# A two-block transformer kernel on one core: first weight blocks paired behind a norm, transfers and subtractions moved, dummy products at five norms

### What is the reference?

```python
def rmsnorm(x, g):
    xf = x.astype(jnp.float32)
    y = xf * lax.rsqrt(jnp.mean(xf * xf, axis=-1, keepdims=True) + EPS)
    return (y * g.astype(jnp.float32)).astype(x.dtype)

for l in range(DEPTH):                      # first model
    xn = rmsnorm(x, norm_mix[l])
    x = x + (even_mixer if l % 2 == 0 else odd_mixer)(xn, ...)
    x = x + memory_cross_attention(rmsnorm(x, norm_mem_q[l]), rmsnorm(mem, norm_mem_kv[l]), ...)
    h = rmsnorm(x, norm_ffn[l])
    x = x + (swiglu if l % 2 == 0 else moe_swiglu)(h, ...)
x = rmsnorm(x, norm_final)
for l in range(DEPTH):                      # second model
    h = rms_norm(x, norm1_w[l]) * (1.0 + sc1) + sh1
    x = x + g1 * hybrid_mixer(h, w_in[l], w_out[l], ...)
    h = rms_norm(x, norm2_w[l]) * (1.0 + sc2) + sh2
    x = x + g2 * conv_ffn(h, w_gate[l], w_val[l], conv_w[l], conv_b[l], w_down[l])
return rms_norm(x, final_norm_w)
```

### Which lines change?

- Two blocks at once: behind norms 0, 3, 4, 8, 9, 10 and 11 the first two weight blocks are multiplied together. For each 128 features of x, PE does the four products of both blocks with the high part, then for each the two with the low part (`two_blocks`).
- Start: x is loaded first, then only the constants that norm 0 needs, then the first two weight quarters in transfers of 512 KB with semaphores of their own; the rest follows. The square-root table is loaded ahead of the squares.
- Order on ACT and DVE: at the norms, weight rounding (`prep`) and weight subtraction (`low`) that stood between the root and the splitting of x stand behind it; in the feed-forward part and the mixers some are moved or restricted.
- The spread of norm 1 is issued in the middle of a projection instead of ahead of it.
- At norms 3, 4, 9, 10 and 11 PE issues fp32 products of 256 columns whose result is overwritten: two ahead of the wait for the sums, one ahead of the wait for the reciprocal, two behind the spread (`keep_busy`).

```diff
@@ -55,11 +55,12 @@
 _at = 0
-for _name, _n in (("ident", P), ("flip", P), ("before", P), ("ones", P), ("iota", PASSES * CAP), ("tri", NE * NE),
-                  ("chunk_mask", 2 * P), ("eps", 1)):
+for _name, _n in (("ident", P), ("ones", P), ("eps", 1), ("flip", P), ("before", P), ("iota", PASSES * CAP), ("tri", NE * NE),
+                  ("chunk_mask", 2 * P)):
     CONST[_name] = (_at, _n)
...
 NCONST = _at
+NFIRST = CONST["flip"][0]
 EARLY = {"causal": (0, 2 * S), "w_s": (512, 512), "b_s": (1024, 512), "pick": (1536, 512)}
@@ -304,6 +305,9 @@
         const_in = sem("const_in")
+        const_late_in = sem("const_late_in")
+        cols_in = sem("cols_in")
+        first_in = [sem(f"first_in{i}") for i in range(2)]
         early_in = sem("early_in")
@@ -394,14 +398,17 @@
         Q_MOE = first_quarter[units[U_MOE]]
+        EXPOSED = (3, 4, 9, 10, 11)
...
         G.plan("spread0", 1)
-        for k, n in (("f.q", 4), ("f.f", 1), ("f.k", 4), ("line", 1), ("f.S", 4), ("nrm1", 1), ("f.v", 2), ("spread1", 1), ("f.u", 4),
+        for k, n in (("f.q", 4), ("f.f", 1), ("f.k", 4), ("line", 1), ("f.S", 4), ("nrm1", 1), ("f.v", 2), ("f.u", 2), ("spread1", 1), ("f.u2", 2),
                      ("f.vv", 2), ("f.pT", 4), ("f.gm", 4), ("f.pv", 4), ("f.res", 8)):
             G.plan(k, n)
+        for n in range(2):
+            G.at["f.u", 2 + n] = G.at["f.u2", n]
@@ -551,9 +558,15 @@
             sp.dma_start(xT[:, 0:4, :], w["xT"][:, 0:4, :]).then_inc(x_in[0], 16)
-            sp.dma_start(const[:, :], w["const"]).then_inc(const_in, 16)
             sp.dma_start(xT[:, 4:8, :], w["xT"][:, 4:8, :]).then_inc(x_in[1], 16)
-            sp.dma_start(cols[:, :], w["cols"]).then_inc(const_in, 16)
+            sp.dma_start(const[:, 0:NFIRST], w["const"][:, 0:NFIRST]).then_inc(const_in, 16)
+            for k in range(2):
+                a = slice(1024 * k, 1024 * (k + 1))
+                sp.dma_start(ring[slot_of(0)][:, a], w["stream"][0, :, a]).then_inc(first_in[k], 16)
+            sp.dma_start(cols[:, :], w["cols"]).then_inc(cols_in, 16)
+            sp.dma_start(ring[slot_of(0)][:, 2048:4096], w["stream"][0, :, 2048:4096]).then_inc(w_full[slot_of(0)], 16)
+            sp.sem_inc(w_full[slot_of(0)], 16)
+            sp.dma_start(const[:, NFIRST:], w["const"][:, NFIRST:]).then_inc(const_late_in, 16)
@@ -592,14 +605,13 @@
-            load(0)
             sp.dma_start(zs(7), w["w_f"].rearrange("p kb c -> p (kb c)")).then_inc(wf_in, 16)
             load(1)
+            sp.dma_start(zs(10)[0:32, 0:SPAN], w["onehot"]).then_inc(hot_in, 16)
             sp.dma_start(mhat[:, :, :], w["memT"]).then_inc(mem_in, 16)
...
                 load(i)
-            sp.dma_start(zs(10)[0:32, 0:SPAN], w["onehot"]).then_inc(hot_in, 16)
             sp.dma_start(lmask[:, :], w["lmask"]).then_inc(lmask_in, 16)
@@ -663,6 +675,22 @@
+            def two_blocks(dsts, ws, x_hi, x_lo, have_hi, have_lo, one_bank=False):
+
+                for kb in range(KB):
+                    a = slice(kb * P, (kb + 1) * P)
+                    have_hi(kb)
+                    for n in range(2):
+                        hi, lo = ws[n]
+                        pe.matmul(dsts[n], hi[:, a], x_hi(kb), start=(kb == 0 and not (one_bank and n)), stop=False,
+                                  skip_group_check=one_bank)
+                        pe.matmul(dsts[n], lo[:, a], x_hi(kb), start=False, stop=False, skip_group_check=one_bank)
+                for kb in range(KB):
+                    have_lo(kb)
+                    done = [pe.matmul(dsts[n], ws[n][0][:, kb * P:(kb + 1) * P], x_lo(kb), start=False, stop=(kb == KB - 1),
+                                      skip_group_check=one_bank) for n in range(2)]
+                return done
+
             ready = lambda kb: None
@@ -672,8 +700,15 @@
-            def proj_f(nm, j, key, x_hi=xh, x_lo=xl, have=(ready, ready), order=range(KB), between=None):
-                for m in range(4):
+            def proj_f(nm, j, key, x_hi=xh, x_lo=xl, have=(ready, ready), order=range(KB), between=None, paired=False):
+                if paired:
+                    ws = [weights(nm, j, m) for m in range(2)]
+                    for m in range(2):
+                        G.wait_free(pe, key, 4 * j + m)
+                    done = two_blocks([bank[G.bank(key, 4 * j + m)][:, 0:S] for m in range(2)], ws, x_hi, x_lo, *have)
+                    for m in range(2):
+                        G.filled(done[m], key, 4 * j + m)
+                for m in range(2 if paired else 0, 4):
                     if between:
@@ -725,10 +760,17 @@
+            def keep_busy(key, n):
+
+                for _ in range(n):
+                    pe.matmul(bank[G.bank(key)][:, 0:S], ident, const[:, 0:S], start=True, stop=True)
+
             def norm_sums(i):
...
                 G.wait_free(pe, key)
+                if i in EXPOSED:
+                    keep_busy(key, 2)
                 W(pe, "sqa", i)
@@ -742,11 +784,16 @@
                 G.wait_free(pe, key)
+                if i in EXPOSED:
+                    keep_busy(key, 1)
                 W(pe, "rc", i)
...
                 G.filled(mm, key)
+                if i in EXPOSED:
+                    G.wait_drained(pe, f"nrm{i}")
+                    keep_busy(f"nrm{i}", 2)
@@ -799,13 +846,19 @@
                     for f in range(2):
+                        if j == 0 and f == 0:
+                            ws = [weights(f"ffn{i}.gu", 0, g) for g in range(2)]
+                            G.wait_free(pe, key, 0)
+                            done = two_blocks([bank[G.bank(key, 0)][:, g * S:(g + 1) * S] for g in range(2)], ws, xh, xl,
+                                              have_hi, have_lo, one_bank=True)
+                            used(done[0], f"ffn{i}.gu", 0, 0)
+                            G.filled(done[1], key, 0)
+                            continue
                         for g in range(2):
...
                                 G.wait_free(pe, key, f)
-                            start = j == 0 and f == 0 and g == 0
-                            mm = block_products(bank[G.bank(key, f)][:, g * S:(g + 1) * S], hi, lo, xh, xl,
-                                                have_hi if start else ready, have_lo if start else ready)
+                            mm = block_products(bank[G.bank(key, f)][:, g * S:(g + 1) * S], hi, lo, xh, xl, ready, ready)
                             used(mm, f"ffn{i}.gu", j, 2 * f + g)
@@ -834,9 +887,9 @@
-            pe.wait_ge(const_in, 32)
+            pe.wait_ge(const_in, 16)
             norm(0)
-            proj_f("f.q", 0, "f.q", have=split_ready("f"))
+            proj_f("f.q", 0, "f.q", have=split_ready("f"), paired=True)
             G.wait_free(pe, "f.f")
@@ -845,6 +898,8 @@
             pe.wait_ge(hot_in, 16)
+            pe.wait_ge(cols_in, 16)
+            pe.wait_ge(const_late_in, 16)
             G.wait_free(pe, "line")
@@ -864,8 +919,7 @@
             proj_t("f.v", 0)
-            norm_spread(1)
-            proj_f("f.u", 0, "f.u")
+            proj_f("f.u", 0, "f.u", between=lambda m: norm_spread(1) if m == 2 else None)
             proj_t("f.vv", 0)
@@ -936,7 +990,7 @@
             norm(4)
-            proj_f("o.q", 0, "o.q", have=split_ready("o"))
+            proj_f("o.q", 0, "o.q", have=split_ready("o"), paired=True)
             proj_f("o.k", 0, "o.k")
@@ -1113,7 +1167,7 @@
                 rq, rk, rv, hq, kk, hi = fm(zs(0)), fm(zs(1)), zs(2), fm(zs(4)), fm(zs(8)), zs(6)
-                proj_f(f"b{l}.hf", 0, f"b{l}.hf", have=split_ready(f"b{l}"))
+                proj_f(f"b{l}.hf", 0, f"b{l}.hf", have=split_ready(f"b{l}"), paired=True)
                 proj_f(f"b{l}.hq", 0, f"b{l}.hq")
@@ -1218,7 +1272,9 @@
                     nm, j, q = quarters[Q]
-                    if q == 0:
+                    if Q < 2:
+                        act.wait_ge(first_in[Q], 16)
+                    elif q == 0 or Q == 2:
                         wait_unit(act, unit_no[nm, j])
@@ -1298,12 +1354,15 @@
+            act.wait_ge(x_in[0], 16)
+            link(act, act.activation(early_root, xT[:, 0, 0:1], ACT.Sqrt, scale=0.0, bias=1.0), "ac")
             squares(0)
-            prep(1)
-            act.wait_ge(const_in, 32)
+            prep(2)
+            act.wait_ge(const_in, 16)
             root(0)
             split_x(0)
-            prep(3)
+            prep(2)
+            act.wait_ge(cols_in, 16)
             act.wait_ge(wf_in, 16)
@@ -1386,8 +1445,8 @@
                 root(ni)
+                split_x(ni, base)
                 prep()
-                split_x(ni, base)
                 l = i - 1
@@ -1438,8 +1497,8 @@
             root(4)
+            split_x(4)
             prep(2)
-            split_x(4)
             for h in range(4):
@@ -1542,9 +1601,8 @@
                     root(10)
-                prep(2 if l else 0)
                 split_x(8 + 2 * l, 48 * l)
-                prep(2 if l == 0 else 0)
+                prep(2)
```

(42 more changed lines are left out.)

### What did one profiled run look like?

How to read it: one execution, slowest core, us unless ns; L and a number is a source line. 1 busy time by engine, 2 the same in 40 slices (tenths; PEclk the granted TensorE clock), 3 DMA queues, 4 the chain that set the end, 5 groups by cost and what they waited for, 6 DMA issues and landing times.

```text
span 2467.0 us, 39435 instructions
## 1 busy us (share of the span) xinstructions
PE 2381.3 (97%) x14896; PEld 2040.0 (83%) x14896; DVE 1941.6 (79%) x2656; ACT 1522.5 (62%) x2066; POOL 0.8 (0%) x6
## 2 busy tenths in 40 slices
PE   7999999999999999999999999999999999999998
PEld 6898999899867676777777777776889999899998
DVE  5666778886588898989898989897796877796764
ACT  5555443455577777878787878687645553645552
POOL 0000000000000000000000000000000000000000
PEclk9999999999999999999999999999898999999999
DMA  9343668645569898989898989898332568323440
GB/s 366 137 171 137 273 267 344 251 188 205 204 256 359 328 368 307 367 308 366 309 368 309 369 309 365 313 364 336 113 128 103 217 262 318 143 103 136 173 154 18
DMA packets 87982, 623.67 MB, mean 253 GB/s; under 512 B 9732, under 2 KB 11304, under 8 KB 12968
## 3 DMA queue, kind: packets, MB, share of 16 engines
q1 hardware_dynamic: 87312, 621.28, 66.1%
q10 hardware_dynamic: 536, 0.53, 0.1%
HBM read 620.72 MB, written 1.05 MB: 252 GB/s over the span
## 4 chain that ended last, share of the span: by engine, by line
PE 91%; DVE 5%; ACT 3%; issue 1%; DMA 0%; SPq 0%; ACTq 0%; DVEq 0%
PE bank L641 14%; PE bank L639 14%; PE bank L640 14%; PE bank L663 10%; PE bank L659 10%; PE bank L660 10%; PE bank L819 2%; PE bank L818 2%; PE bank L816 2%; DVE ring_r L1636 2%; PE bank L1079 1%; PE bank L1016 1%; PE bank L1152 1%; ACT ring_r L1227 1%; PE bank L1027 1%
## 5 line engine op out<-in xcount | busy, mean ns | idle before, releaser
L1636 DVE TENSOR_TENSOR ring_r<-ring,ring_r 128x1024 fp32r<-128x1024 f32 x402 | 490.2, 1222 | 210.1 <-ACT ring_r L1227 209.6
L1227 ACT ACTIVATE ring_r<-ring 128x1024 fp32r<-128x1024 f32 x402 | 423.0, 1056 | 310.8 <-PE bank L663 146.5
L659 PE MATMUL bank<-XH,ring_r 128*128 128x256 f32 x2112 | 533.3, 289 | 17.0 <-ACT XH L1257 7.3
L660 PE MATMUL bank<-XH,ring_r 128*128 128x256 f32 x2112 | 529.5, 287 | 0.0
L2104 DVE TENSOR_TENSOR ring_r<-ring,Z_r 128x1024 fp32r<-128x1024 f32 x336 | 410.9, 1225 | 50.8 <-ACT Z_r L1478 50.8
L2104 DVE TENSOR_TENSOR ring_r<-ring,mhat_r 128x1024 fp32r<-128x1024 f32 x336 | 407.8, 1220 | 38.6 <-ACT mhat_r L1478 36.9
L659 PEld LDWEIGHTS bank<-XH,ring_r 128*128 128x128 f32 x2112 | 414.6, 196 | 20.0 <-issue 10.2
L1478 ACT ACTIVATE mhat_r<-ring 128x1024 fp32r<-128x1024 f32 x336 | 356.0, 1062 | 109.8 <-PE bank L641 107.8
L1478 ACT ACTIVATE Z_r<-ring 128x1024 fp32r<-128x1024 f32 x336 | 356.2, 1061 | 104.3 <-PE bank L641 104.3
L660 PEld LDWEIGHTS bank<-XH,ring_r 128*128 128x128 f32 x2112 | 414.8, 196 | 0.1
L640 PE MATMUL bank<-ring_r,xn_r 128*96 128x512 f32 x896 | 351.6, 392 | 0.0
(11 more groups left out here) (333 smaller groups left out, 3463.5 us busy)
## 6 DMA issues: line engine op xcount, KB each, us to landing
ring<-in_experts SPq DMA_DIRECT2D x336, 1024.0 KB, 6.8
ring<-in_stream SPq DMA_DIRECT2D x246, 1024.0 KB, 7.0
ring<-in_stream SPq DMA_DIRECT2D x6, 512.0 KB, 4.8
xT<-in_xT SPq DMA_DIRECT2D x2, 512.0 KB, 5.3
mhat<-in_memT SPq DMA_DIRECT2D x1, 1024.0 KB, 16.7
swap<-in_early SPq DMA_DIRECT2D x1, 1024.0 KB, 18.7
swap<-in_late SPq DMA_DIRECT2D x1, 1024.0 KB, 10.0
out_T<-xn SPq DMA_DIRECT2D x8, 128.0 KB, 2.0
```

The lines of the kernel that those rows point to most:

```text
L659: pe.matmul(dst, hi[:, a], x_hi(kb), start=(n == 0), stop=False)
L660: pe.matmul(dst, lo[:, a], x_hi(kb), start=False, stop=False)
L1227: act.activation(wh(Q), raw(Q), ACT.Copy).then_inc(sems["whi"], 1)
L1636: dve.tensor_tensor(raw(Q, ring_r), raw(Q), wh(Q).bitcast(F32), ALU.subtract).then_inc(sems["wlo"], 1)
```

### How fast was the old version?

| | |
|---|---|
| median of 3 runs | 2465.68 us (2463.83 to 2468.88) |
| the profiled execution | 2468.76 us, span 2467.0 us |
| PE busy | 2381.3 us (97%) |
| PE weight load busy | 2040.0 us (83%) |
| DVE busy | 1941.6 us (79%) |
| ACT busy | 1522.5 us (62%) |
| mean granted clock of PE | 0.977 |
| chain that ended last | PE 91%, DVE 5%, ACT 3%, issue 1% |
| transfers | 623.67 MB, mean 253 GB/s |

### What did the forecast say?

PE, busy 97% of the span, was taken to set the end; start 6.5, five norms 12, norm 8 2 and norm 1 1 sum to 21.5 us, so 2465.7 becomes about 2444 us, range 2434 to 2454.

### What happened to the run time?

Faster: a run takes 1.4% less time than it did.

The changed kernel takes 2431.45 us, the median of 4 runs (2430.69 to 2432.78), against 2464.76 us before (4 runs, 2462.50 to 2468.88): 33.3 us faster, a ratio of 0.9864 with a 95% interval of 0.9846 to 0.9881. The forecast was 2444 us. The profiled executions are the slowest of the kernel before (2468.8 us) and the fastest of the changed one (2430.7 us), so their spans lie 38.1 us apart and the medians 33.3 us.

A forecast was written before the change was run, and what follows sets the result against it.

The forecast's parts named there:

- The start: Before the first real product: smaller constants first, half-megabyte weight pieces and an early table load, first product near 14; 6.5 us booked.
- Norm 8, paired without dummies: At norm 8: the first two weight blocks paired, with no dummy products, gives 2 us.
- Five norms: Norms 3, 4, 9, 10, 11: 1.0 plus 1.7, less 0.3, so 2.4 us each, 12 in all.
- the pair with dummies: First two blocks behind each of the five norms, dummies trusted for only part of the clock: 1.7 us booked each.
- a price for either clock: Pairing at a norm: up to 2.9 us with PE at the full clock, about 1.3 at the 0.50 level.
- a branch for dummies that hold the clock everywhere: Whole kernel: if the dummies hold the clock everywhere, about 2436 us; no chance of its own given.
- The row that gave the low price: Profile row after such a norm's wait, read as granted clock 0.50 (1.2 GHz level) with 18 products in 5.4 us.
- The order: At the five norms: weight subtraction moved behind the norm's own rows, 1.0 us each.
- late weight quarters: At each of the five norms: 0.3 us taken off the gain for weight quarters that come late.
- Norm 1: At norm 1: its spread issued later gives 1 us.
- The rival that would have made the kernel slower: Five norms: third block over 2 us late, dummies cost 2 to 3 us each on the path; 2472 us, slower 0.03.

### Why was the prediction wrong in size?

The direction and most of the account held: PE sets the end, the start and the norms are where it waits. The forecast was 21.5 us (2444 us, range 2434 to 2454) and the change gave 33.3. Two terms were too small, the five norms and norm 1, and one was missing.

**The start: foreseen.** Smaller first transfers, an early load of the square-root table and a pair of blocks were to give 6.5 us. The trace gives 6.3: the first real product starts at 14.68 us instead of 19.13, and the second block, which had waited for its weights, runs inside the pair and ends at 22.05 us instead of 28.40. No run put the start back by itself.

**Norm 8, paired without dummies: foreseen.** 2 us booked, 2.5 in the traces, of which 1.2 arise in the pair. No run put it back by itself.

**Five norms: 12 us booked, 21.7 in the traces (20.5 with the third block), and this is the larger miss.** The term that was mis-sized is the pair with dummies: 1.7 us per norm booked, because the dummies were trusted to hold the clock only in part, and 2.9 measured. With pairs, dummies and order all undone at norms 3, 4, 9, 10 and 11 the kernel took 2451.4 us instead of 2431.5, so they are worth 20.0 us in time. The main cause is the pairs together with a clock that the dummies hold. By the sum of the five stretches from the last product ahead of the norm to the end of the second block behind it: 68.6 us with neither, 66.9 with the dummies alone, 66.5 with the pairs alone, 54.0 with both. So 14.6 us come from the two together, 10.8 of them from neither alone (14.6 - 1.7 - 2.1). In the time of the whole kernel neither alone gains anything (2446.2 us with the dummies alone and 2444.1 with the pairs alone, against 2441.1 with neither), and both together give 9.6 us. The other 5 us are lost outside these stretches: 1.2 us at the late third blocks of two norms, and the rest in stages with equal code, where the trace of the changed kernel has more pieces of lower clock.

The reason is that two limits lie one behind the other. DVE scales x and then makes its low parts, and a first block alone can't end before the last low part is there. At norm 9, without pairs and at a granted clock of 1.00, it ended 0.45 us behind the low parts; at a clock of 0.74 over the stretch it ended 0.53 us behind them. A faster PE only waits longer. Pairing fills that wait with the second block, and then PE is the limit: at norm 9 its 32 products with the high parts take 3.9 us at the 2.4 GHz level (0.12 us apart) and just fit into the wait, while without the dummies, at a mean clock of 0.73, they took 6.4 us (most of them 0.21 us apart) and the pair overran it by nearly all that pairing saves.

The forecast had a price for either clock, 2.9 us for a pair at the full one and 1.3 at the low one, and booked 1.7 between them. It had also a branch for dummies that hold the clock everywhere, 2436 us (2438 by its own terms), which came nearest. The stretches give 2.9 us per norm for a pair with dummies, 2.6 for the pair where both kernels have dummies, and only 0.4 for a pair without them. The row that gave the low price was read as 18 products in 5.4 us at a clock of 0.50; it holds 14 products of the block, 0.21 us apart, and four of the spread ahead of them. The dummies cost nothing on the path: in the changed kernel the sums, the spread and the first product of norm 9 come no later relative to the norm's start than without them (the spread ends 2.9 us behind the last product ahead of the norm with dummies, and 3.0 without).

The order was booked at 1.0 us per norm and is worth 1.4 (7 us in all) when pairs and dummies are absent. On top of pairs and dummies it shortens the five stretches by 6.6 us, but with the old order put back the kernel took 2431.9 us, the same time. Of the 6.6 us, 1.2 are the third block, which the new order makes late. In stages with equal code the trace with the old order lacks five pieces of low clock, 7.7 us in all, and is 2.8 us slower at two other places, which gives back close to 5 us. Whether the order causes that was not found: the mean clock differs in the same way in all four executions of each kernel, so it isn't chance of one execution, but nothing in the traces ties it to the norms. The 0.3 us per norm that were taken off for late weight quarters were about right in sum: the third block is on time behind three norms and 0.4 and 0.8 us late behind norms 4 and 10, 1.2 us against 1.5 booked.

**Norm 1: 1 us booked, 5.9 in the traces, 5.5 in time** (2437.0 us with its spread put back alone, where 3.2 us of the trace lie at norm 1 and most of the rest at two later norms). The step that failed is that only the move of the spread was priced, and not what had to happen ahead of it. Before the spread, ACT must load the square-root table and take the root, and in the kernel before it rounds a weight quarter first. Timeline of ACT in the kernel before, while PE stood idle from 68.21 to 71.23, and then in the changed kernel:

```profile
68.25 1.06 ACT L1227 ACTIVATE ring_r<-ring 128x1024 fp32r<-128x1024 f32 x1 [0.67 <-PE bank L641]
69.33 1.28 ACT L1238 ACT_TABLE_LOAD   x1
70.62 0.26 ACT L1238 ACTIVATE tiny<-bank,const 128x2 f32<-128x2 f32 x1
```

```profile
62.98 1.28 ACT L1294 ACT_TABLE_LOAD   x1
64.28 0.26 ACT L1294 ACTIVATE tiny<-bank,const 128x2 f32<-128x2 f32 x1
```

Before, PE stood idle for 3.02 us over this, and then ran most of a block at half the pace: its 24 products took from 72.07 to 77.49, 5.4 us instead of 2.9. Now it runs two blocks of the projection meanwhile. The two parts, idle time and clock, were both in the trace of the kernel before: this wait is 3.02 of the 11.9 us that the spreads waited for the reciprocal. In the run with the spread put back only the idle part shows at norm 1 (3.2 us); the clock fell at two other norms instead. The Trainium skill, ScalarE: Activation LUTs, What ACT_TABLE_LOAD costs, has about 1283 ns for the load and about 1380 ns of drain. The trace agrees on the first; the root starts 0.02 us behind the load, so no drain lies between them here.

**The mixer behind norm 4: nothing booked, 1.8 us in the traces.** Away from the norms the moved subtractions had been priced only as a risk. Here they end a wait of PE of 2.44 us for a weight subtraction, and another of 0.9 us is new. The trace with pairs, dummies and order undone at the five norms lacks the first wait too, but no run put these subtractions back by themselves.

**The rival that would have made the kernel slower** wanted a third block late by over 2 us and dummies that cost 2 to 3 us on the path, at each of the five norms. Neither happened: the third block is late by 0.4 and 0.8 us at two norms, and the five norms with dummies and without pairs are 1.7 us shorter than with neither. With 2 us for the block its prices add up to 2464 to 2469 us, not to the 2472 it gave.

### What carries over to other kernels?

Where two limits lie behind one another (an elementwise split and then PE at a low clock), price the parts of a change together, for each state of the other: at the norms here each alone gave about 2 us and both gave 14.6. A wait of PE cost its length and, behind it, up to 2.5 us of products at half clock (a block of 24 took 5.4 us instead of 2.9), so count both, and look at what the engine ahead must do first (a table load) before pricing a moved instruction. When one part is taken back, compare the traces stage by stage as well as the times: stages with equal code moved by 5 us between one pair of kernels here and by 10 between another, as much as the part in question.

### What was not expected of the hardware?

The granted clock falls also in stages that the change doesn't touch, for instance at the change of experts, in some kernels and not in others: 0.91 over 20 us in one and 1.00 in another for the same code, about 1.5 us each time. The kernel before varies between 2457.7 and 2468.9 us over 11 runs, with mean clocks from 0.980 to 0.976; how much of that the clock makes was not taken apart.

Dummies do not always hold the clock: with the spread of norm 1 put back, norms 4 and 10 kept their dummies and still took 12.7 and 14.4 us instead of 11.6 and 12.1, at granted clocks of 0.87 and 0.76. With the pairs taken out norm 10 had 0.89. What decides it was not found.
